# Routing to experts from the residual rows, with another token selection, alternating score halves, and three expert weight loads placed behind the stores of the normed rows

## The edit

The scores of attention are made in the order of halves: matmuls on the rows 0 to 63 and 64 to 127 of the array take turns, where before two of one half followed each other (and two banks are filled together). The logits no longer come from `h2`: the raw rows `xbuf` are turned (half of them inside the last part of the output projection), multiplied by router weights that were scaled by `scale2`'s factors, and VectorE multiplies by the row's reciprocal root and adds a constant of each request. ScalarE and GpSimd make three of the four `h2` tiles (multiply on GpSimd, scale on ScalarE, add on GpSimd), VectorE the fourth. The selection compares all pairs in every group of four logits at once and lists each expert's tokens in four columns, so that `ids` need no tile numbers; the counts of tiles, the table of tiles, the positions and the gate factors are made behind `ids`, in the first expert tiles. The loads of down 0, gate 1 and up 1 wait until `h2` is stored. VectorE in place of GpSimd makes the low parts of the first gate matrix, and GpSimd both of the first up matrix.

```diff
+        g += [(f"score{b}.{j}", "v") for j in SCORE_ORDER]
...
             load_in(0, 0, 0)
             load_in(0, 0, 1)
+            sp.wait_ge(h2_stored, 16 * TT)
+            load_down(0, 0)
             load_in(1, 1, 0)
             load_in(1, 1, 1)
-            load_down(0, 0)
...
-                for n in range(A_HEADS // 2):
-                    name = f"score{b}.{n}"
-                    wait_bank(pe, name)
-                    for h in (2 * n, 2 * n + 1):
-                        at, j = h // PAIRS * A_HD, h % PAIRS
-                        mm = pe.matmul(bank(name)[:, (h % 2) * SEQ:(h % 2 + 1) * SEQ],
-                                       rot[at:at + A_HD, 1 + j, b * P:(b + 1) * P],
-                                       rot[at:at + A_HD, 0, r * SEQ:(r + 1) * SEQ],
-                                       start=True, stop=True)
-                    mm.then_inc(psum_full, 1)
+                for n in range(2):
+                    names = [f"score{b}.{n}", f"score{b}.{n + 2}"]
+                    for name in names:
+                        wait_bank(pe, name)
+                    for i in range(2):
+                        for kv, name in enumerate(names):
+                            j = 2 * n + i
+                            mm = pe.matmul(bank(name)[:, i * SEQ:(i + 1) * SEQ],
+                                           rot[kv * A_HD:(kv + 1) * A_HD, 1 + j, b * P:(b + 1) * P],
+                                           rot[kv * A_HD:(kv + 1) * A_HD, 0, r * SEQ:(r + 1) * SEQ],
+                                           start=True, stop=True)
+                            if i == 1:
+                                mm.then_inc(psum_full, 1)
...
-            pe.wait_ge(router_landed, 16 * 2)
-            for t in range(TT + 1):
-                if t < TT:
-                    pe.wait_ge(h2_ready, t + 1)
-                    for h in range(2):
-                        transposes(f"h2T{t}.{h}", [h2[:, t, (4 * h + n) * P:(4 * h + n + 1) * P]
-                                                   for n in range(4)])
-                if t >= 1:
-                    name = f"logit{t - 1}"
-                    wait_bank(pe, name)
-                    wait_emptied(pe, f"h2T{t - 1}.1")
-                    product(name, bank(name, 20), lambda k: h2T[:, (t - 1) % 2, k, :],
-                            lambda k: router_w[:, k, :], KD)
-
+            def router_shift():
+                wait_bank(pe, "shiftw")
+                pe.wait_ge(router_landed, 16 * 2)
+                product("shiftw", bank("shiftw", 20)[0:REQS, :], lambda k: modT[:, 6 + k // 4, k % 4, :],
+                        lambda k: router_w[:, k, :], KD)
+
+            def spread_shift():
+                wait_bank(pe, "shiftwb")
+                wait_emptied(pe, "shiftw")
+                for r in range(REQS):
+                    mm = pe.matmul(bank("shiftwb")[:, r * 20:(r + 1) * 20],
+                                   ident[0:REQS, r:r + 1].to_broadcast([REQS, P]), shift_w, start=True, stop=True)
+                mm.then_inc(psum_full, 1)
+
+            def turn_x1(t, h):
+                wait_emptied(pe, f"wo{t}.{h}")
+                transposes(f"x1T{t}.{h}", [xbuf[:, t, (4 * h + n) * P:(4 * h + n + 1) * P] for n in range(4)])
+
+            def route_half(r, h):
+
+                for g in range(4):
+                    mm = pe.matmul(bank(f"router{r}")[g * QUAD:(g + 1) * QUAD, 0:SEQ], scaled_w[:, r, 4 * h + g, :],
+                                   x1T[:, 4 * h + g, r * SEQ:(r + 1) * SEQ], start=(h == 0), stop=(h == 1))
+                return mm
+
+            def sum_logits(r):
+                name = f"logits{r}"
+                wait_bank(pe, name)
+                wait_emptied(pe, f"router{r}")
+                for t in range(TPR):
+                    mm = pe.matmul(bank(name)[:, t * 20:(t + 1) * 20],
+                                   router_parts[:, r * SEQ + t * P:r * SEQ + (t + 1) * P], lc["pick"],
+                                   start=True, stop=True)
+                mm.then_inc(psum_full, 1)
+
+            router_shift()
+            for j in range(4):
+                pe.wait_ge(merged_ready, 2 * j + 2)
+                tokens_out(("wo0", j), [f"wo{t}.0" for t in range(TT)], merged)
+                if j == 0:
+                    spread_shift()
+            for j in range(4):
+                if j == 3:
+                    for t in range(TT):
+                        turn_x1(t, 0)
+                tokens_out(("wo1", j), [f"wo{t}.1" for t in range(TT)], merged)
+
+            turn_x1(0, 1)
+            turn_x1(1, 1)
+            pe.wait_ge(weights_scaled, 1)
+            wait_emptied(pe, "x1T3.0")
+            for r in range(REQS):
+                wait_bank(pe, f"router{r}")
+                route_half(r, 0)
+            turn_x1(2, 1)
+            turn_x1(3, 1)
+            wait_emptied(pe, "x1T1.1")
+            route_half(0, 1).then_inc(psum_full, 1)
+            wait_emptied(pe, "x1T3.1")
+            route_half(1, 1).then_inc(psum_full, 1)
+            pe.wait_ge(late_landed, 16)
+            for r in range(REQS):
+                sum_logits(r)
...
-            pe.matmul(bank(name, 80), lc["ones"], chosen_before, start=True, stop=False)
-            mm = pe.matmul(bank(name, 64), lc["tri"], route[:, 128:192], start=False, stop=True)
+            pe.matmul(bank(name, 64), lc["trim"], chosen, start=True, stop=False)
+            mm = pe.matmul(bank(name, 64), lc["ones"], chosen_upto, start=False, stop=True)
             mm.then_inc(psum_full, 1)
 
             name = "ids"
             wait_bank(pe, name)
+            pe.wait_ge(hot_tiles_ready, 1)
             for n in range(2 * TT):
-                pe.wait_ge(hot_slots_ready, 2 * n + 2)
-                mm = pe.matmul(bank(name, 2 * MAX_PAIRS), hot_place[n], hot_tile[n], start=(n == 0),
+                pe.wait_ge(hot_places_ready, n + 1)
+                mm = pe.matmul(bank(name, IDS_W), hot_place[n], hot_tile[:, n, :], start=(n == 0),
                                stop=(n == 2 * TT - 1))
             mm.then_inc(psum_full, 1)
 
+            name = "counts"
+            wait_bank(pe, name)
+            pe.matmul(bank(name, N_EXP), lc["ones"], chosen_upto.rearrange("p (e t) -> p e t", t=TT)[:, :, TT - 1],
+                      start=True, stop=True).then_inc(psum_full, 1)
...
+            def empty_x1(t, h):
+                wait_full(act, f"x1T{t}.{h}")
+                act.activation(x1T[:, 4 * h:4 * h + 4, t * P:(t + 1) * P],
+                               bank(f"x1T{t}.{h}").rearrange("p (k t) -> p k t", t=P), ACT.Copy).then_inc(act_emptied, 1)
+
+            def square_x1(t):
+                wait_emptied(act, f"wo{t}.1")
+                ins = act.activation(sqjunk1, xbuf[:, t, :], ACT.Square, accum_out=small[:, 40 + t:41 + t])
+                link(ins)
+
             for t in range(TT):
-                wait_emptied(act, f"wo{t}.1")
-                link(act.activation(sqjunk, xbuf[:, t, :], ACT.Square, accum_out=small[:, 40 + t:41 + t]))
-                act.activation(small[:, 44 + t:45 + t], small[:, 40 + t:41 + t], ACT.Sqrt, scale=1.0 / D,
-                               bias=eps[:, 0:1]).then_inc(x1_root, 1)
-            for t in range(TT):
-                for h in range(2):
-                    wait_full(act, f"h2T{t}.{h}")
-                    if t >= 2:
-                        wait_full(act, f"logit{t - 2}")
-                    act.activation(h2T[:, t % 2, 4 * h:4 * h + 4, :],
-                                   bank(f"h2T{t}.{h}").rearrange("p (k t) -> p k t", t=P),
-                                   ACT.Copy).then_inc(act_emptied, 1)
+                empty_x1(t, 0)
+            square_x1(0)
+            empty_x1(0, 1)
+            empty_x1(1, 1)
+            for t in range(1, TT):
+                square_x1(t)
+            act.activation(small[:, 44:48], small[:, 40:44], ACT.Sqrt, scale=1.0 / D, bias=eps[:, 0:1]
+                           ).then_inc(x1_root, 1)
+            act.wait_ge(rstd_ready, 1)
+            for t in range(TT - 1):
+                act.wait_ge(u_ready, TT + t + 1)
+                act.activation(u_rows[:, t, :], u_rows[:, t, :], ACT.Copy, scale=rstd[:, t:t + 1]).then_inc(v_ready, 1)
...
+            for t in range(2, TT):
+                wait_full(dve, f"x1T{t}.1")
+                emptied(dve.tensor_copy(x1T[:, 4:8, t * P:(t + 1) * P],
+                                        bank(f"x1T{t}.1").rearrange("p (k t) -> p k t", t=P)))
+            for r in range(REQS):
+                wait_full(dve, f"router{r}")
+                emptied(dve.tensor_copy(router_parts[:, r * SEQ:(r + 1) * SEQ], bank(f"router{r}", SEQ)))
+            dve.wait_ge(x1_root, 1)
+            dve.reciprocal(rstd, small[:, 44:48]).then_inc(rstd_ready, 1)
+            dve.wait_ge(rstd_ready, 1)
+            dve.wait_ge(late_landed, 16)
+            for t in range(TT):
+                r, name = t // TPR, f"logits{t // TPR}"
```

(194 more changed lines are left out.)

307 lines of the change are left out of this document (154 added, 153 removed).

## The program it belongs to

```python
def hier_moe(h, rg_w, rg_b, re_w, re_b, w_gate, w_up, w_down):
    t = h.reshape(-1, D)
    g_logits = (t @ rg_w).astype(F32) + rg_b.astype(F32)
    g_prob = jax.nn.softmax(g_logits, axis=-1)
    grp = jnp.argmax(g_logits, axis=-1)
    p_grp = jnp.take_along_axis(g_prob, grp[:, None], axis=-1)
    e_logits = ((t @ re_w).astype(F32) + re_b.astype(F32)).reshape(-1, N_GROUPS, EXPERTS_PER_GROUP)
    e_in_grp = jnp.take_along_axis(e_logits, grp[:, None, None], axis=1)[:, 0]
    top_v, top_i = lax.top_k(e_in_grp, TOP_K)
    top_w = jax.nn.softmax(top_v, axis=-1) * p_grp
    ...
    for e in range(N_EXPERTS):
        he = jax.nn.silu(t @ w_gate[e]) * (t @ w_up[e])
        out = out + dense_w[:, e:e + 1] * (he @ w_down[e])

def encoder_layer(...):
    ...
    x = x + g1 * (merged @ w_out)
    h2 = rms_norm(x, norm2_g) * (1 + sc2) + sh2
    x = x + g2 * hier_moe(h2, rg_w, rg_b, re_w, re_b, w_gate, w_up, w_down)
```

## Baseline

| | us |
|---|---|
| median of 3 runs | 852.57 |
| lowest, highest | 851.3, 854.39 |
| the profiled execution: its own time | 853.12 |
| its span in the profile | 851.3 |

### Profiler output for the unedited kernel

The page is one execution under the profiler, slowest core; times in us unless marked ns, Lnnn a source line. Parts: engine busy times, 40 slices in busy tenths (PEclk is TensorE's granted clock), DMA queues, the critical chain, the costliest instruction groups (busy, mean ns, idle before and its releaser), DMA issues.

```text
span 851.3 us, 10032 instructions
## 1 busy us (share of the span) xinstructions
PE 741.4 (87%) x3748; PEld 595.2 (70%) x3748; DVE 513.2 (60%) x641; ACT 384.9 (45%) x454; POOL 415.7 (49%) x167
## 2 busy tenths in 40 slices
PE   2889999989999999979997339999999999999920
PEld 1666777767888888868886337777778777787720
DVE  0435544350654456794237555888888878888827
ACT  3322222313425324423214226677767677777513
POOL 0422332333423223356731432878877887887740
PEclk9899999989999999999996559999999999999975
DMA  8949565447332232272318617999999999996353
GB/s 329 306 119 366 158 199 175 153 169 222 90 88 75 62 87 75 80 281 99 99 50 333 284 49 300 365 377 393 405 391 376 396 383 374 397 389 263 123 198 147
DMA packets 78026, 196.31 MB, mean 231 GB/s; under 512 B 13366, under 2 KB 46302, under 8 KB 71336
## 3 DMA queue, kind: packets, MB, share of 16 engines
q1 hardware_dynamic: 66368, 160.51, 52.1%
q0 software_dynamic: 5680, 21.81, 7.2%
q10 hardware_dynamic: 5944, 13.52, 4.3%
HBM read 179.00 MB, written 16.83 MB: 230 GB/s over the span
## 4 chain that ended last, share of the span: by engine, by line
PE 45%; POOL 19%; issue 11%; DVE 9%; POOLq 8%; DMA 4%; ACT 1%; SPq 1%; DVEq 0%; ACTq 0%
PE psum L723 31%; POOL up_low L2119 11%; POOLq L2138 8%; POOL down_low L2119 5%; PE psum L799 3%; DMA slots<-ada_w 2%; PE psum L781 2%; POOL inout L2114 2%; PE psum L948 2%; PE psum L715 2%; PE psum L893 1%; DMA front_ring<-w_in 1%; PE psum L928 1%; PE psum L809 1%; PE psum L907 1%
## 5 line engine op out<-in xcount | busy, mean ns | idle before, releaser
L2060 POOL TENSOR_TENSOR low_ring<-front_ring,high_ring 128x1024 fp32r<-128x1024 f32 x52 | 127.6, 2455 | 258.9 <-ACT high_ring L1176 258.9
L1176 ACT ACTIVATE high_ring<-front_ring 128x1024 fp32r<-128x1024 f32 x52 | 55.0, 1058 | 206.5 <-PE psum L723 143.1
L723 PE MATMUL psum<-chunk_high,xsT_low 128*128 128x512 f32 x264 | 107.3, 407 | 9.7 <-POOL up_low L2119 5.3
L1350 ACT ACTIVATE chunk_high<-front_ring 128x2048 fp32r<-128x2048 f32 x48 | 91.7, 1915 | 47.9 <-DVE inout L1968 24.3
L723 PE MATMUL psum<-h_low,high_ring 128*128 128x512 f32 x296 | 111.9, 396 | 0.0
L723 PE MATMUL psum<-chunk_high,xsT_high 128*128 128x512 f32 x264 | 104.0, 394 | 0.0
L2119 POOL TENSOR_TENSOR down_low<-front_ring,chunk_high 128x2048 fp32r<-128x2048 f32 x16 | 90.7, 5668 | 15.5 <-ACT chunk_high L1350 15.5
L723 PE MATMUL psum<-h_high,low_ring 128*128 128x512 f32 x232 | 94.9, 409 | 3.1 <-DVE h_low L1542 2.7
L723 PE MATMUL psum<-h_high,high_ring 128*128 128x512 f32 x232 | 91.2, 393 | 0.0
L1956 DVE TENSOR_TENSOR down_low<-front_ring,chunk_high 128x2048 fp32r<-128x2048 f32 x16 | 58.3, 3646 | 29.0 <-ACT chunk_high L1350 29.0
L1350 ACT ACTIVATE chunk_high<-slots 128x2048 fp32r<-128x2048 f32 x32 | 61.1, 1913 | 27.9 <-PE psum L1014 14.6
(11 more groups left out here) (294 smaller groups left out, 1557.3 us busy)
## 6 DMA issues: line engine op xcount, KB each, us to landing
front_ring<-w_down SPq DMA_DIRECT2D x16, 2048.0 KB, 11.5
front_ring<-w_in SPq DMA_DIRECT2D x34, 512.0 KB, 5.7
xbuf<-ada_w SPq DMA_DIRECT2D x32, 512.0 KB, 4.7
slot<-w_gate SPq DMA_DIRECT2D x8, 2048.0 KB, 11.4
slots<-w_up SPq DMA_DIRECT2D x8, 2048.0 KB, 10.5
slots<-w_gate SPq DMA_DIRECT2D x8, 2048.0 KB, 11.3
front_ring<-w_up SPq DMA_DIRECT2D x8, 2048.0 KB
y_rows<-inout ACTq DMA_DIRECT2D x16, 512.0 KB, 10.9
```

What stands on the lines that cost most here:

```text
L723: mm = pe.matmul(out, lhs(a, k), rhs(b, k), start=(start and k == 0 and a == 1), stop=(stop and k == count - 1 and (a, b) == (0, 0)))
L1176: act.activation(dst, src.rearrange("p (k n) -> p k n", k=KD), ACT.Copy).then_inc(high_ready, 1)
L1350: act.activation(chunk_high[place], raw_chunk(q, which, j), ACT.Copy).then_inc(chunk_split, 1)
L2060: pool.tensor_tensor(low, src, high.bitcast(F32), ALU.subtract).then_inc(low_ready, 1)
```

## A guess before measuring

A serial chain from the output projection through `ids` to the next weights asked for was taken as the bound, ahead of a full expert loop. Terms -12 - 8 + 5 + 4 + 1 - 5 = -15 took 852.6 to 837 us, range 828 to 847.

## Timing with the edit

New time over old: 0.9877, so faster.

| | us |
|---|---|
| before, median of 4 runs | 853.21 |
| changed, median of 4 runs | 842.64 |
| ratio, with its 95% interval | 0.9877 (0.9851 to 0.9904) |
| the changed kernel's profiled execution | 841.02, span 839.2 |

What follows compares the result with a forecast made beforehand.

Steps and rivals of the forecast that it cites:

- The logits: Behind the output projection: logits from turned residual rows would be done 14 us after it, a gain of 12 us.
- The selection: From logits to `ids`: about half the operations, 15 us with two or three stalls beside GpSimd, a gain of 8 us.
- Inside the projections: Transposes and small shift products added inside the projection would cost 5 us.
- The gather of the first rows: Before the first expert product: the delayed 6 MB of weights still run while first rows are gathered, costing 4 us.
- Table work in the first tiles: Table work left in the first expert tiles would cost 1 us.
- The scores: Attention's four score blocks, 2.96 us each: overlapping halves of the array gain up to 6 us, taken as 5.

## Afterwards

### Why the prediction held, and which of its terms missed

The forecast was 837 us, range 828 to 847; measured were 842.6, 1.2% under before. The direction held, and so did the mechanism in the main: a serial chain that becomes shorter, ahead of an expert loop that doesn't change. The sum was -15 us and -12.1 came between the profiles. That the two are so close is in part luck. Two costs were put too low (by 2.6 and 3.9 us) and two gains too high (by 2.2 and 2.7), and the gain at the logits, put 7.2 us too low, made up for most of it.

**Main cause of the gain.** The chain from the end of the output projection to the list of token numbers is 25.0 us shorter, 24.5 us in place of 49.5. The expert loop behind it, with TensorE 97% and DMA 99% busy, handed the gain on: from the first weights asked for in the loop to the end, 335.1 us before and 335.3 after.

**The logits (forecast -12, measured -19.2).** Turning the raw rows, half of them inside the projection, brought the first selection operation from 26.1 to 7.0 us behind it. The forecast had put it at 14, without working that out from rows; this is its largest miss. The stretch is cut at the same events in both profiles, but no run puts the old logits back alone, so how much of the 19.2 us each part of the new way brings isn't shown. Part of what the forecast left out is the clock: before, TensorE idled 4.7 us behind the projection and then had a granted clock of 0.50, eight transposes in 1.94 us; now it goes straight on at 1.00, eight in 1.03 us.

**The selection (forecast -8, measured -5.8).** It takes 17.5 us in place of 23.3. The forecast named two or three stalls beside GpSimd and there were three: VectorE operations of 0.49, 0.24 and 0.36 us took 2.52, 1.84 and 2.95. With GpSimd's additions left out the selection took 11.3 us, so the stalls cost 6.2. The Trainium skill, page SBUF — State Buffer, section "SBUF: two separate sides", says that a VectorE operation with two SBUF inputs and a GpSimd operation that reads SBUF share a port pair under an exclusive lock, which the one that starts first holds until it ends; the traces agree for these three (2.52 us beside a 2.55 us addition, 0.49 without it). For the scan told under the gather they agree only in part: in the run with the loads behind the gather it began 0.33 us before GpSimd's first subtraction and still ended with the second, and there the measurement decides.

**Inside the projections (forecast +5, measured +7.6).** This term missed by an event that the diff shows: the shift's product is first in the order and in bank 0, where the last up projection group is. TensorE waited 2.44 us for it, and soon after the clock fell: the mean was 0.89 from 400 to 410 us, and for about 3 us products that take 0.39 us took 0.63. With that product behind the first part of the projection, the stretch was 4.1 us shorter and 3.5 us above before. Of these 3.5, the turns inside the projection take 1.66 us and the two small products 0.56 and 0.62; the rest isn't assigned.

**The gather of the first rows (forecast +4, measured +7.9).** This is the largest cost that the change brought, about twice the charge. From the list of tokens to the first expert product the changed kernel takes 17.4 us, before 9.5. The loads of down 0, gate 1 and up 1, 6 MB held back until `h2` is stored, start at 476.7 and the gather at 480.3, and its rows are used at 492.6. With the loads behind the gather TensorE waited 6.35 us for it in place of 13.21. That alone brought the first product only 1.9 us earlier, since VectorE's split of the turned rows was then late by a scan that had taken 9.36 us beside GpSimd's subtractions. With the tile counts moved behind the split as well, the product came 10.6 us behind the list. So two waits of similar length lay side by side, and the forecast counted one. The Trainium skill, page DMA: Bandwidth & Descriptors, section "Queues, rings and completion order", says that each DMA engine takes turns between queues with work, packet by packet; the gather is slowed and not stopped, 12.3 us from issue to use against 4.5 before, which agrees.

**Table work in the first tiles (forecast +1, measured -0.1).** From the first product to the next loads it took 7.4 us, before 7.5. But this work also has the scan, which stands ahead of the first product; in the changed kernel its 9.35 us cost nothing only because the gather took as long.

**The scores (forecast -5, measured -2.3 in the profile, -3.8 by its clean blocks).** Turns between the halves of the array take a block from 2.96 to 2.00 us, a third and not the half that bounds it, and the clean stretches from block to block went from 35.1 to 34.14 us. In this profile the first stretch was longer (35.8), with a mean clock of 0.91 from 205 to 225 us; before it was 1.00. With the old order alone put back the blocks were 2.96 us again. The Trainium skill, page TensorEngine Tiling (Array Packing), section "Theoretical Speedup", gives up to 2x for a small dimension of 64 or less; the trace shows 1.48x here, so the measured figure decides.

Sum by the profiles, with 0.4 us less ahead of the scores and 0.2 more in the loop: -0.4 - 2.3 + 7.6 - 19.2 - 5.8 + 7.9 - 0.1 + 0.2 = -12.1 us, rounding apart. Of the 15.5 us that the gather and the projections gave back, the runs show 11.0 to be avoidable where they arise: 4.1 with the shift's products moved, and 6.9 with the loads behind the gather and the counts behind the split. Less reaches the end (2.9 us of the second, counted from the end of the projection).

**How far the loop hands a gain on.** Between the two kernels it did. But with the shift's products moved, with GpSimd's additions left out, with loads and counts moved, and with the old order of the scores the loop took 337.5 to 338.4 us in place of 335.3. All four lose at the same place, between the fourth and the fifth gate matrix that the loop asks for: TensorE waits 2.6 to 3.1 us for a gather that takes about 14 us from issue to use, where the changed kernel's took 11.6 and the wait was 0.3, and in three of the four the clock falls behind the wait (a mean of 0.63 to 0.65 over the next 4.6 us; with loads and counts moved it stays at 1.00). Why this gather is slower there stays open. An earlier start alone doesn't explain it, since with the old order of the scores the loop started later than in the changed kernel (509.0 against 503.9) and lost there too.

### What to carry to other kernels

A transfer that is held back to keep the queue free for one step falls on the next; put it behind the small transfer that the chain waits for, and then look at who waits for the large one (ScalarE waited 12.0 us for gate 1 here, and 3.6 us were lost between the loop's first two gate matrices). When two engines' waits end at about the same time, removing one shows only part of its cost (1.9 us of 6.9), so look at what ends next before judging a cause. A small product that needs a busy bank costs its wait and then the clock: 4.1 us for a 0.56 us product. A loop that is full still loses time where one small gather in it comes late, so check each of its steps before counting on it to hand a gain on.

### What the hardware showed that was not expected

- VectorE's scan of 128x16 elements took 9.36 us and not only as long as one GpSimd operation. It began at 481.35 while a gather was being issued, before GpSimd's first subtraction (481.68), and ended with the second (490.65): it got no turn between back-to-back GpSimd operations. Begun within the second subtraction it took 2.94 us and ended with it, and ahead of both it took 0.19.
- Two score matmuls of 64 rows on different halves overlap by a third: 16 in 2.00 us, against 2.96 on one half.
- A gather beside only 2 MB of weights took 9.1 us from issue to use, against 12.3 beside 6 MB and 5.4 alone: a third of the bytes brought over half of the delay.
- The clock fell in different places from run to run with the same work: TensorE was busy 18.74 of the 20 us from 205 to 225 in the changed kernel, at a mean clock of 0.91, and as long in the run with the shift's product moved, at 1.00.
